# A deeper ring for the early expert rows, shared with the experts' stage, and a reordered spreading stage

**Profiler page.** One profiled execution on the slowest core, in us unless ns is written; L12 is line 12 of the kernel. 1 busy time (PEld: TensorE's weight loads), 2 busy tenths in 40 slices (PEclk: granted clock), 3 DMA queues, 4 the chain that ended last, 5 costly groups with the idle time before them and its releaser, 6 DMA issues. The chain is left out here.

```text
span 2951.6 us, 54161 instructions
## 1 busy us (share of the span) xinstructions
PE 2696.7 (91%) x21113; PEld 1685.6 (57%) x21301; DVE 2089.9 (71%) x3804; ACT 1279.6 (43%) x2187; POOL 931.1 (32%) x563
## 2 busy tenths in 40 slices
PE   8888999987999999999979999968888878899998
PEld 4454465565677777777744656635666654344443
DVE  6474289997888888888876267746777754677742
ACT  4574243487333333333341257745555533333321
POOL 0762454500555555555420222223333321000000
PEclk9898999999999999999989899979999999999999
DMA  4005644567999999999842332141111125523321
GB/s 147 29 1 199 209 143 143 186 254 292 392 378 363 363 360 361 360 362 366 298 149 62 122 96 66 32 142 36 49 46 36 39 69 188 201 70 102 112 81 51
DMA packets 278540, 513.30 MB, mean 174 GB/s; under 512 B 19472, under 2 KB 166544, under 8 KB 276432
## 3 DMA queue, kind: packets, MB, share of 16 engines
q1 hardware_dynamic: 241488, 376.48, 37.2%
q0 software_dynamic: 36864, 134.23, 11.7%
HBM read 445.05 MB, written 65.60 MB: 173 GB/s over the span
## 5 line engine op out<-in xcount | busy, mean ns | idle before, releaser
L1880 PE MATMUL banks<-gated_hi,v_hi 128*128 128x384 bf16 (+2 forms) x1536 | 335.0, 273 | 0.0
L1880 PE MATMUL banks<-gated_lo,v_hi 128*128 128x384 bf16 (+2 forms) x1536 | 335.0, 273 | 0.0
L1880 PE MATMUL banks<-gated_hi,v_lo 128*128 128x384 bf16 (+2 forms) x1536 | 335.0, 273 | 0.0
L1718 POOL DMA_INDIRECT gathered_u<-in_u_rows,first_tile_rows x128 | 212.4, 1659 | 298.5 <-DVE gathered_dots L1826 156.1
L1723 POOL DMA_INDIRECT gathered_v<-in_v,first_tile_rows x128 | 175.6, 1372 | 201.8 <-DVE x_tokens L1818 181.9
L1880 PEld LDWEIGHTS banks<-gated_hi,v_hi 128*128 128x128 bf16 x1536 | 150.2, 98 | 55.5
L1867 PE MATMUL banks<-act_hi,u_hi 128*128 128x384 bf16 x512 | 168.0, 328 | 12.0 <-DVE u_lo L1804 12.0
L1788 ACT CAST gated_hi<-gated 128x384 bf16<-128x384 f32 x128 | 65.5, 512 | 254.2 <-DVE gated L1840 254.2
L2511 POOL MEMSET between<- 128x2048 bf16 x48 | 86.6, 1804 | 265.7 <-PE banks L3248 265.7
L1818 DVE SCALAR_TENSOR_TENSOR x_tokens<-gathered_v,gathered_weights,x_tokens 128x1024 f32<-128x1024 f32 x128 | 164.0, 1281 | 6.1 <-DVE gathered_weights L1809 3.0
L1867 PE MATMUL banks<-act_lo,u_hi 128*128 128x384 bf16 x512 | 167.9, 328 | 0.0
(11 more groups left out here) (620 smaller groups left out, 7471.0 us busy)
## 6 DMA issues: line engine op xcount, KB each, us to landing
shared_room<-in_u SPq DMA_DIRECT2D x128, 512.0 KB, 7.8
shared_hi<-in_v SPq DMA_DIRECT2D x64, 512.0 KB, 13.1
shared_lo<-in_v SPq DMA_DIRECT2D x64, 512.0 KB, 5.8
gate_tables<-gate_piece SPq DMA_DIRECT2D x12, 2048.0 KB, 8.5
gate_group<-gate_tables SPq DMA_DIRECT2D x32, 768.0 KB, 10.2
late_raw<-in_ffn_up SPq DMA_DIRECT2D x22, 1024.0 KB, 7.5
early_gelu<-early_gelu_columns SPq DMA_DIRECT2D x64, 192.0 KB, 1.9
gelu_early_rows<-early_gelu SPq DMA_DIRECT2D x32, 384.0 KB, 11.7
```

The costliest lines, as they stand in the source:

```text
L1718: pool.indirect_dma_start(gu[:, n % GROUP, :], None, u_table, bass.IndirectOffsetOnAxis(ap=rows.index[:, 0, n:n + 1], axis=0)).then_inc(gu ...
L1880: m = pe.matmul(ps[:, bank, to:to + width], v[:, j, cols], w[:, j, tok:tok + width], start=start and n == 0 and to == 0, stop=stop and n = ...
```

**Old kernel.**

| quantity | value |
|---|---|
| median time | 2952.65 us (2952.58 to 2958.16, 3 runs) |
| profiled execution, span | 2951.6 us |
| TensorE busy | 2696.7 us, 91% |
| VectorE busy | 2089.9 us, 71% |
| ScalarE busy | 1279.6 us, 43% |
| GpSimd busy | 931.1 us, 32% |
| 605 to 720 us: VectorE busy | 112.25 of 115 us |
| 800 to 1320 us: TensorE busy | 520 of 520 us |

**Computes.**

```python
q = (xc @ peer_wq).reshape(TOKEN_CHUNK, PEER_HEADS, PEER_DQ)
s1 = jnp.einsum('chd,nd->chn', q[..., :half], peer_keys[0])
s2 = jnp.einsum('chd,nd->chn', q[..., half:], peer_keys[1])
v1, i1 = lax.top_k(s1, PEER_TOPK)
v2, i2 = lax.top_k(s2, PEER_TOPK)
cand_s = (v1[..., :, None] + v2[..., None, :]).reshape(TOKEN_CHUNK, PEER_HEADS, -1)
cand_i = (i1[..., :, None] * N_KEYS + i2[..., None, :]).reshape(TOKEN_CHUNK, PEER_HEADS, -1)
top_s, pos = lax.top_k(cand_s, PEER_TOPK)
e = jnp.take_along_axis(cand_i, pos, axis=-1)
g = jax.nn.softmax(top_s, axis=-1)
h = jax.nn.gelu(jnp.einsum('cd,chkd->chk', xc, peer_u[e]))
return jnp.einsum('chk,chkd->cd', g * h, peer_v[e])
```

**Change tried.**

- The ring of early rows has six buffers in place of three, is owned by the experts' rows, and the experts' stage uses two places of it for its own rows.
- In picking, GpSimd's low parts of each tile's rows wait until VectorE has begun that tile; gelu results are stored from ScalarE's queue, and SyncE only loads, for 54 rows in place of 51.
- In spreading, TensorE runs 48 early passes before the first batch's matmuls, then 14 a batch and 28 ahead of the last batch; ScalarE and VectorE handle early rows one step earlier. The one-hot tables are merged, and the gated products wait for both one-hots of their batch instead of the second alone.
- The experts' first two rows are loaded ahead of batch 20 and split at the end of the spreading stage. In the first group of the experts' stage the gathered dot products come after the rest of each row.

```diff
-EARLY_RING = 3
+EARLY_RING = 6
...
-        self.u_raw = rows.u_raw
-        self.uh = sb("early_u_hi", [P, EARLY_RING, KD, P], BF16)
-        self.ul = sb("early_u_lo", [P, EARLY_RING, KD, P], BF16)
+        self.u_raw, self.uh, self.ul = rows.u_raw, rows.uh, rows.ul
...
-                for i in range(EARLY_PICKING):
-                    early.store(sp, i)
-                    early.load(sp, i + 4)
+                for i in range(4, EARLY_PICKING + EARLY_RING):
+                    early.load(sp, i)
 
             @block.gpsimd
             def _(pool):
                 for i in range(EARLY_PICKING + EARLY_RING):
+                    t, n = divmod(i - EARLY_RING, PER_TILE)
+                    if i >= EARLY_RING and n == 0:
+                        pool.wait_ge(steps, LINKS_BEFORE[t])
                     early.low(pool, i)
 
...
-                for i in range(EARLY_RING):
+                for i in range(3):
                     early.high(act, i)
                 keep(0)
+                for i in range(3, EARLY_RING):
+                    early.high(act, i)
                 for t in range(NT):
                     for n in range(PER_TILE):
                         early.gelu(act, PER_TILE * t + n)
                         early.high(act, PER_TILE * t + n + EARLY_RING)
+                        early.store(act, PER_TILE * t + n)
                         if n == 3 and t + 1 < NT:
                             keep(t + 1)
...
                 def tile(t, slot):
+                    assert count[0] == LINKS_BEFORE[t]
...
+        self.uh = sb("u_hi", [P, EARLY_RING, KD, P], BF16)
+        self.ul = sb("u_lo", [P, EARLY_RING, KD, P], BF16)
         self.u_landed = [k.sem(f"u_landed{j}") for j in range(2 * LIVE)]
+        self.u_hi, self.u_lo = k.sem("u_hi_done"), k.sem("u_lo_done")
...
+    def ring(self, j):
+
+        return (EARLY + j) % EARLY_RING
+
+    def first_high(self, act, early, j):
+        act.wait_ge(self.u_landed[j], 16)
+        act.wait_ge(early.h_ready, EARLY + j - EARLY_RING + 1)
+        act.copy(self.uh[:, self.ring(j)], self.u_raw[:, j]).then_inc(self.u_hi, 1)
+
+    def first_low(self, dve, early, j):
+        dve.wait_ge(self.u_hi, j + 1)
+        dve.wait_ge(early.h_ready, EARLY + j - EARLY_RING + 1)
+        dve.tensor_tensor(self.ul[:, self.ring(j)], self.u_raw[:, j], self.uh[:, self.ring(j)], ALU.subtract).then_inc(self.u_lo, 1)
...
+    TOTAL = (EARLY - EARLY_PICKING) * 3 * KD
+    FIRST_PASSES = 48
+    PASSES = (TOTAL - FIRST_PASSES) // (NBATCH - 1)
+
+    def passed_by(i):
+
+        if i < 0:
+            return 0
+        return TOTAL if i == NBATCH - 1 else FIRST_PASSES + PASSES * i
 
     def finished(i):
 
         return [EARLY_PICKING + n for n in range(EARLY - EARLY_PICKING)
-                if PASSES * i < 3 * KD * (n + 1) <= PASSES * (i + 1)]
+                if passed_by(i - 1) < 3 * KD * (n + 1) <= passed_by(i)]
...
                 for i in range(NBATCH):
+                    if i == NBATCH - 4:
+                        for j in range(LIVE):
+                            sp.wait_ge(early.u_lo, EARLY - 3 + j)
+                            rows.load_u(k, sp, 0, 0, j)
                     for n in finished(i):
+                        early.load(sp, n + EARLY_RING)
                         early.store(sp, n)
-                        early.load(sp, n + 4)
                     if (i + 1) % (TCH // NB) == 0:
                         store((i + 1) // (TCH // NB) - 1)
-                sp.wait_ge(early.u_lo, EARLY)
-                for j in range(LIVE):
-                    rows.load_u(k, sp, 0, 0, j)
...
-                def batch(i, slot, turn):
-                    dve.tensor_tensor(second[:, slot], row, picks(1, i), ALU.is_equal).then_inc(second_hot, 1)
+                def batch(i, slot):
                     if at(i, 2):
                         dve.wait_ge(spread, NB * i - NB)
-                    dve.tensor_tensor(first[:, slot], row, picks(0, i), ALU.is_equal).then_inc(first_hot, 1)
-                    dve.wait_ge(second_hot, i + 1)
-                    dve.tensor_tensor(g_hi[:, slot], second[:, slot], picks(2, i), ALU.mult).then_inc(gates_on, 1)
-                    dve.tensor_tensor(g_lo[:, slot], second[:, slot], picks(3, i), ALU.mult).then_inc(gates_on, 1)
+                    dve.tensor_tensor(hot[:, slot, 1], row, picks(1, i), ALU.is_equal).then_inc(hots, 1)
+                    dve.tensor_tensor(hot[:, slot, 0], row, picks(0, i), ALU.is_equal).then_inc(hots, 1)
+                    dve.wait_ge(hots, 2 * i + 2)
+                    for part in range(2):
+                        dve.tensor_tensor(gated[:, slot, part], hot[:, slot, 1], picks(2 + part, i), ALU.mult).then_inc(gates_on, 1)
                 for i in range(NBATCH):
-                    batch(i, i % 2, i // 2)
-                    for n in finished(i - 2) if i >= 2 else []:
+                    batch(i, i % 2)
+                    for n in finished(i - 1) if i >= 1 else []:
                         if n + EARLY_RING < EARLY:
                             early.low(dve, n + EARLY_RING)
+                for j in range(LIVE):
+                    rows.first_low(dve, early, j)
...
-                        pe.wait_ge(first_hot, i + 1)
                         pe.wait_ge(gates_on, 2 * i + 2)
...
                 for i in range(NBATCH):
+                    early.dense(pe, passed_by(i) - passed_by(i - 1))
                     for n in range(4):
                         quad(4 * i + n)
-                    early.dense(pe, PASSES)
...
                 for i in range(NBATCH):
-                    for n in range(4):
-                        keep(4 * i + n)
                     for n in finished(i):
                         early.gelu(act, n)
                         early.high(act, n + EARLY_RING)
+                    for n in range(4):
+                        keep(4 * i + n)
+                for j in range(LIVE):
+                    rows.first_high(act, early, j)
...
-                    act.copy(uh[:, j], u_raw[:, slot * LIVE + j]).then_inc(u_hi, 1)
+                    act.copy(uh[:, ring(j)], u_raw[:, slot * LIVE + j]).then_inc(u_hi, 1)
...
-                u_high(0, 0, 0, 0)
-                u_high(0, 0, 0, 1)
...
-                    for j in range(GROUP):
+                    def dot(j):
                         dve.wait_ge(gu_landed[j], 16 * g + 16)
                         if at(g, 1) or j >= 1:
                             dve.wait_ge(dotted, GROUP * g + j)
                         dve.tensor_tensor_reduce(prod[:], gu[:, j, :], rows.first[:], 1.0, 0.0, ALU.mult, ALU.add,
                                                  dots[:, slot, j:j + 1]).then_inc(dotted, 1)
+                    for j in range(GROUP):
+                        if at(g, 1):
+                            dot(j)
...
                         dve.wait_ge(w_hi, GROUP * g + (j + 1))
                         dve.tensor_tensor(wl[:, j, :], gh[:, j % 2, :], wh[:, j, :], ALU.subtract).then_inc(w_lo, 1)
-                u_low(0, 0, 0)
-                u_low(0, 0, 1)
+                        if not at(g, 1):
+                            dot(j)
```

More of the change, by code:

```diff
@@ L1211, in load, with store @@
                      ).then_inc(self.u_landed[i % 4], 16)
-    def store(self, sp, i):
-        sp.wait_ge(self.ge_done, i + 1)
-        sp.dma_start(self.k.dram["early_gelu"][:, i, :], self.ge[:, i % 4, :]).then_inc(self.ge_stored[i % 4], 16)
+    def store(self, eng, i):
+        eng.wait_ge(self.ge_done, i + 1)
+        eng.dma_start(self.k.dram["early_gelu"][:, i, :], self.ge[:, i % 4, :]).then_inc(self.ge_stored[i % 4], 16)
     def low(self, eng, i):
@@ L1256, in gelu @@
         act.activation(self.ge[:, i % 4, :], self.k.ps[:, self.bank(i), 0:DT], ACT.Gelu_apprx_tanh).then_inc(self.ge_done, 1)
+LINKS_OF_TILE = 26
+LINKS_BEFORE = [1] + [4 + t * LINKS_OF_TILE for t in range(1, NT)]
 PIECES = ((0, 0, 1, 16), (16, 1, 3, 8), (32, 3, 8, 4), (52, 8, 16, 1))
@@ L1525, in spread_gates @@
     NBATCH = DT // NB
-    PASSES = (EARLY - EARLY_PICKING) * 3 * KD // NBATCH
+    TOTAL = (EARLY - EARLY_PICKING) * 3 * KD
[5 more added lines that the diff above has]
+        return TOTAL if i == NBATCH - 1 else FIRST_PASSES + PASSES * i
     def finished(i):
         return [EARLY_PICKING + n for n in range(EARLY - EARLY_PICKING)
-                if PASSES * i < 3 * KD * (n + 1) <= PASSES * (i + 1)]
+                if passed_by(i - 1) < 3 * KD * (n + 1) <= passed_by(i)]
     with ExitStack() as stage:
@@ L1535, in spread_gates @@
         sel16 = stage.enter_context(nc.sbuf_tensor("picked_16", [P, 4, DT], BF16))
[L1536 to L1539, removed]
+        hot = stage.enter_context(nc.sbuf_tensor("one_hots", [P, 2, 2, NB // TI, NKEYS, TI], BF16))
+        gated = stage.enter_context(nc.sbuf_tensor("one_hots_gated", [P, 2, 2, NB // TI, NKEYS, TI], BF16))
         tab = stage.enter_context(nc.sbuf_tensor("gate_piece", [P, 2, NKEYS, TCH], F32))
@@ L1544, in spread_gates @@
```

(20 more changed lines are left out.)

**Forecast.** VectorE was taken to set picking and spreading, TensorE the experts' stage. TensorE would start the experts 3.7 us earlier and give back about 0.5, so about 3.2 us reach the end: 2949.4 us, with 2943 to 2955 us 8 times in 10.

**After the run.** Run time went up by 1.4%.

The changed kernel takes 2993.45 us (2990.14 to 2994.32) against 2954.73 us before: the ratio is 1.0136, with a 95% interval of 1.0123 to 1.0148. It is 39 us slower, where 2949.4 us and a range of 2943 to 2955 us had been forecast.

The account below looks back on a forecast made before the run.

Parts of the forecast that it names:

- in spreading VectorE runs without a pause: Spreading stage: VectorE was taken to work unbroken from 593.40 to 717.26 us, 109 operations in 123.9 us.
- three low parts: Picking: the deeper ring moves three low parts to GpSimd, taking 3.4 us off VectorE.
- a linked wait: Spreading, each batch: gated products wait for the one-hot issued just before, costing 0.11 us a batch, 2.6 us in all.
- The counter-case: Start of spreading: ScalarE waits for row loads behind the experts' v rows, VectorE stalls up to 6 us; 2956 us.
- The 28 passes ahead of the last batch: End of spreading: they cost about 1.5 us between VectorE's last table and the last store.
- The two middle terms: Experts' stage: TensorE starts 3.7 us earlier, and something like 0.5 us of it is given back at the first weighing.
- The gate table: Experts' first group: the first weighing waits for this table, loaded only with the stage, giving back something like 0.5 us.
- The gated products now wait for the one-hot issued just before them: Spreading, each batch: the wait replaces an overlap of about 0.08 us by a 0.03 us gap, 2.6 us in all.
- Picking keeps its length: Picking: low parts still follow TensorE's rows, one each 3.9 us; only its end comes some 1.4 us earlier.

**Why the prediction was wrong.**

**The main cause.** The forecast was 2949.4 us, 3.2 us faster; the kernel took 2993.45 us. In the spreading stage the changed kernel issues the load of an early row in the same step in which ScalarE casts it. SyncE works through one list, and for seven of the ten rows the load stands right behind the store of a gate piece, which waits for ScalarE's copies of a batch before. For five of them, when SyncE gets there, ScalarE is a gelu away from the cast. It then waits for the whole transfer, 8.2 to 8.8 us from the load's issue to the cast, and VectorE, which sets the stage, waits for the cast. ScalarE waited 57.2 us for nine loads (0.5 us before) and VectorE 40.6 us for nine casts (none before). With the loads one row further ahead, and everything else as changed, the kernel took 2948.07 us instead of 2993.45. With the late load alone put into the kernel before, it took 2970.96 us instead of 2953.76.

**The step that failed: "in spreading VectorE runs without a pause".** That was so in the kernel before and was carried over to the changed one: the forecast took the 109 operations in 123.9 us of the old trace, subtracted three low parts, added a linked wait, and put VectorE's waits for casts at nothing. The trace after shows 40.6 us of them. It never asked for each of the ten casts left when its load would be issued. It had the pieces. The diff shows the load moved to the head of the step, which looks earlier, and its index moved from n + 4 to n + 6, which also looks earlier. But the cast of the step moved from n + 3 to n + 6. The lead of the load over the cast went from one row to none. It was lost already at the end of picking, where the kernel before has loaded 52 rows (the description of the change says 51) and cast 51, while the changed kernel has loaded 54 and cast 54. Lead has to be counted as the index loaded minus the index cast at the same step, not by the place of the line.

**The counter-case: right mechanism, a seventh of the size.** It named ScalarE waiting for row loads ahead of the first batch, with VectorE stalled by up to 6 us, and gave 2956 us. The wait that it named, at the start, where the experts' v rows stand in the queue, was there: ScalarE waited 4.1 us and VectorE 0.5 us. But it is not the one that costs; the wait comes back with most rows. One stall of up to 6 us became 40.6 us in nine.

**The rest of the sum came close once the loads were ahead, in part by luck.** With the loads one row further ahead:
- VectorE's last table ended at 715.16 us instead of 717.26 before, 2.1 us earlier. Of this 1.7 us are an earlier start of the stage and only 0.4 a shorter stretch, where 1.4 and 0.8 had been forecast.
- The last gate piece was issued at 721.35; "about 1 us earlier" than 722.92 was forecast, and it was 1.6. The 28 passes ahead of the last batch cost 0.5 us between last table and last store, not 1.5.
- TensorE started the experts at 728.13 instead of 734.02, 5.9 us earlier where 3.7 was forecast.
- The last gathered row was added at 1483.2 instead of 1486.4, 3.2 us earlier. That is the forecast's 3.2 us to the end of the experts' stage.

The two middle terms were off in opposite directions. The start came earlier than forecast because the last store took 6.7 us to let the stage end, instead of 7.9. But 2.7 us, not 0.5, were given back in the experts' first group. The gate table did not do it alone: ScalarE waited 8.9 us there for a v row. That row's load landed 17.3 us after its issue, 17.6 before, so the transfer had not become slower. But it was issued at 740.30 instead of 743.13, only 2.8 us earlier, for SyncE's list of the experts' stage starts when all engines leave the spreading stage, and that was 2.7 us earlier (728.10 against 730.82). TensorE waited 2.3 us in this group and not at all before. So what the rows already split win for it beyond the earlier end of the stage was lost at this load. This is read from one pair of traces; no run tests it.

The match of 3.2 us is no proof of the sum. The start of the spreading stage lay between 591.46 and 593.40 us in the six profiled kernels, and the kernel before with nothing but late loads, whose picking stage is almost the same, entered it at 591.91. So the 1.7 us may be chance. The whole kernel with loads ahead was 5.7 us faster than the one before (2948.07 against 2953.76 us), and in the profiled executions 6.3 us; the 3.1 us beyond the 3.2 arise behind the experts' stage, where the two kernels do not differ; the kernel before ran between 2950.34 and 2958.36 us on that chip.

**"The gated products now wait for the one-hot issued just before them", 0.11 us a batch: right in the trace, not visible in the time.** With the loads ahead, the step from the second one-hot to the gated product was 1.25 us with the wait and 1.14 us without it. With the wait undone the kernel took 2948.91 us, no different from 2948.07 within the intervals.

**"Picking keeps its length": right.** The deeper ring and the gate changed little. The first batch of the spreading stage began at 592.74 us against 593.40 before, 0.7 us earlier where 1.4 had been forecast; both lie within the differences between profiled kernels just named.

**TensorE and the clock.** From 590 to 725 us the granted clock, as a share of the full 2.4 GHz, was 0.95 before and 0.83 after; with loads ahead it was 0.98. With loads ahead TensorE was busy for 41.6 of the first 48 us of the stage (592 to 640) at a clock of 0.99, in the changed kernel, with its stalls, for 33.2 at 0.86, before for 39.0 at 0.89. The rows do not show the clock causing any of the loss: VectorE's waits account for it without it.

**The size of each wait: the gate piece ahead of the load.** Besides its index the load also changed its place. In the kernel before it is issued right behind the small gelu store, with the gate piece, if one is due, behind it, and the twelve loads of its spreading stage landed 3.3 to 6.5 us after their issue, 5.0 in the median. In the changed kernel the seven loads right behind a gate piece took 8.2 to 8.9 us. One with no gate piece right ahead of it, issued at 597.96 us, was cast at 603.35, after 5.4 us. So some 3 us of each full wait of 8.5 go with the gate piece ahead, by this comparison. The Trainium skill, page "DMA: Bandwidth & Descriptors", section "Two DMAs through the same engine are not ordered", says that within one queue of one DMA engine descriptors start in order and are pipelined; the longer landing behind the store agrees with that. It stays open what the time would be with the load at the same step but ahead of the gate-piece store: no such kernel was tried.

**What to carry to other kernels.**

When a ring gets deeper or steps are reordered, write down for each step which index is loaded and which is consumed, and keep the difference at least one transfer's landing long; here a lead of none instead of one row turned a gain of 6 us into a loss of 39. Look at what stands before a load in the list of the engine that issues it: a store that waits for the consumer's previous work ties the load to the consumer. A ring of converted rows that is twice as deep gives no lead if the raw loads are still issued at the step that needs them.

**What the runs showed of the hardware.**

A 512 KB load issued 0.4 us after a 2 MB store on the same queue landed after 8.2 to 8.9 us in the changed kernel (seven loads). In the kernel before, where no gate piece is right ahead of them, twelve such loads took 3.3 to 6.5 us. An unrelated transfer ahead is thus part of a load's price. A lead taken from the median to landing of the profile's page, which is over all loads of that kind in the kernel (7.8 us before, 8.3 after), can be too short: with the loads one row ahead the slowest of this stage took 10.1 us.

A VectorE operation behind one of 1.22 us starts 1.25 us after the start of that one if it waits for it, and 1.14 us if it does not (128x2048 bf16, two-input operations).
